# One product for mask and running sums in the SSD scan, the first norm moved between the SSD output products, ten up products ahead of the scan

**Profile.** How to read it: one execution, slowest core, us unless ns; L and a number is a source line. 1 busy time by engine, 2 the same in 40 slices (tenths; PEclk the granted TensorE clock), 3 DMA queues, 4 the chain that set the end, 5 groups by cost and what they waited for, 6 DMA issues and landing times.

```text
span 3057.9 us, 58969 instructions; the slowest of 8 cores (3046.7 to 3057.9 us)
## 1 busy us (share of the span) xinstructions
PE 2754.4 (90%) x17500; PEld 1419.2 (46%) x17810; DVE 1778.6 (58%) x3836; ACT 1487.5 (49%) x4060; POOL 1157.7 (38%) x1570
## 2 busy tenths in 40 slices
PE   3967779999999999999999999999999999998977
PEld 2434434555445544455445544455445544454433
DVE  4645628674387537775387536775387636764231
ACT  2545516654266534665266534665266534664231
POOL 1036631354504562155503562154503562154501
PEclk9976689999999999999999999999999999999989
DMA  9987485796553355433553345433553354343534
GB/s 194 229 158 150 111 200 179 175 213 174 195 187 132 130 185 186 151 121 125 194 185 132 132 163 202 146 132 117 197 190 132 132 165 180 119 155 135 186 135 142
DMA packets 83285, 494.23 MB, mean 162 GB/s; under 512 B 10256, under 2 KB 10768, under 8 KB 34960
## 3 DMA queue, kind: packets, MB, share of 16 engines
q1 hardware_dynamic: 75312, 435.32, 41.7%
q0 software_dynamic: 7664, 55.12, 11.4%
HBM read 466.59 MB, written 79.45 MB: 179 GB/s over the span
## 4 chain that ended last, share of the span: by engine, by line
PE 60%; DVE 12%; DMA 11%; issue 10%; ACT 5%; POOL 1%; SPq 0%; DVEq 0%; ACTq 0%; POOLq 0%
PE psf L498 36%; PE psf L737 13%; DMA yp<-s_xb 2%; DMA wb_xbc<-s_wsl 2%; DMA s_wsl<-wb_gat 2%; DMA s_wsl<-w_xbc 2%; PE psf L790 1%; DVE s_HD L1468 1%; PE psf L788 1%; DMA s_wsl<-w_ada 1%; PE psf L649 1%; DVE s_VT L1264 1%; DMA s_wsl<-wb_so 1%; DVE s_xn L1248 1%; DVE s_bc L1479 1%
## 5 line engine op out<-in xcount | busy, mean ns | idle before, releaser
L498 PE MATMUL psf<-s_uT,s_wsl 128*128 128x512 bf16 x3493 | 798.8, 385 | 78.9 <-DVE s_bc L1481 28.1
L498 PEld LDWEIGHTS psf<-s_uT,s_wsl 128*128 128x128 bf16 x3584 | 349.2, 99 | 507.5 <-issue 117.4
L498 PE MATMUL psf<-s_VT,s_wsl 128*128 128x512 bf16 x1964 | 466.1, 380 | 7.2 <-DVE s_VT L1264 2.8
L737 PE MATMUL psf<-s_wsl,s_HD 128*128 128x512 bf16 x1977 | 468.4, 380 | 3.9 <-issue 0.9
L1185 ACT ACTIVATE s_E<-psf,s_da 128x128 f32<-128x128 f32 x1024 | 291.9, 368 | 228.4 <-PE psf L790 225.7
L1851 POOL TENSOR_TENSOR s_xg<-s_xs_all,s_wts 128x256 bf16<-128x256 bf16 x256 | 162.3, 634 | 611.5 <-DVE s_wts L1624 611.1
L1873 POOL TENSOR_TENSOR s_zs_all<-s_ybf,s_zs_all 128x256 bf16<-128x256 bf16 x256 | 176.8, 691 | 504.3 <-DVE s_ybf L1657 504.1
L1638 DVE TENSOR_TENSOR s_Mg<-s_E,psf 128x512 bf16<-128x512 f32 (+1 forms) x264 | 176.5, 668 | 253.0 <-ACT s_E L1185 251.2
L498 PEld LDWEIGHTS psf<-s_VT,s_wsl 128*128 128x128 bf16 x2048 | 194.3, 98 | 201.3 <-issue 7.5
L737 PEld LDWEIGHTS psf<-s_wsl,s_HD 128*128 128x128 bf16 x2048 | 196.1, 98 | 196.1 <-issue 2.4
L1017 ACT ACTIVATE s_HD<-psf,s_colp 128x512 f32<-128x512 f32 x256 | 195.5, 783 | 182.8 <-PE psf L498 137.3
(11 more groups left out here) (277 smaller groups left out, 4309.4 us busy)
## 6 DMA issues: line engine op xcount, KB each, us to landing
s_wsl<-wb_xbc SPq DMA_DIRECT2D x56, 1024.0 KB, 5.6
s_wsl<-wb_up SPq DMA_DIRECT2D x56, 1024.0 KB, 4.8
s_wsl<-wb_dn SPq DMA_DIRECT2D x56, 1024.0 KB, 4.9
s_xb<-xp SPq DMA_DIRECT2D x64, 512.0 KB, 4.5
s_wsl<-wb_z SPq DMA_DIRECT2D x28, 1024.0 KB, 5.5
s_wsl<-wb_gat SPq DMA_DIRECT2D x28, 1024.0 KB, 6.2
s_wsl<-wb_so SPq DMA_DIRECT2D x28, 1024.0 KB, 7.7
x_scr<-s_xb SPq DMA_DIRECT2D x32, 512.0 KB, 6.9
```

The costliest lines, as they stand in the source:

```text
L498: inst = e.matmul(out, lhsT=l, rhs=r, start=(i == 0), stop=(i == n - 1))
L737: inst = e.matmul(bank[j][0:nt, 0:512], lhsT=HD_[:, fc, o:o + nt], rhs=state["W"][:, kk, :], start=(fc == 0), stop=(fc == 31))
```

**Old kernel.**

| | before |
|---|---|
| median of 3 runs | 3063.8 us (3063.34 to 3066.0) |
| the profiled execution's time, its span | 3058.95 us, 3057.9 us |
| the cores' spans | 3046.7 to 3057.9 us |
| granted TensorE clock, mean | 0.960 to 0.964 |
| busy: TensorE, VectorE, ScalarE, GpSimd | 90%, 58%, 49%, 38% |
| moved by DMA | 494.23 MB, mean 162 GB/s |

**Task.**

```python
u = rms_norm(x, g_pre_mix) * (1 + sc1) + sh1          # the first norm
...
a_cs = jnp.cumsum((dt * a).reshape(b, nc, cl, G, J), axis=2)
seg = a_cs[:, :, :, None] - a_cs[:, :, None, :]
causal = jnp.tril(jnp.ones((cl, cl), dtype=bool))[None, None, :, :, None, None]
decay = jnp.exp(jnp.where(causal, seg, -jnp.inf))
cb = jnp.einsum('bclgn,bcsgn->bclsg', cr, br)
y_diag = jnp.einsum('bclsg,bclsgj,bcsgjp->bclgjp', cb, decay, xr)
...
x = x + gt1 * rms_norm(mix, g_post_mix)
v = rms_norm(x, g_pre_mlp) * (1 + sc2) + sh2
hdn = jnp.square(jax.nn.relu(v @ w_up))
x = x + gt2 * rms_norm(hdn @ w_down, g_post_mlp)
```

**Patch.** Mask and running sums become one product of 512 columns: `segw` (a shifted identity whose rows 125 to 127 are ones) against `segr`, which holds the mask in rows 0 to 124 and, in rows 125 to 127, the three parts of the running sums of the item's four heads; a second product of 8 columns adds the mask's last rows. Those three rows are written to a scratch in DRAM once per tile and brought back for each item by a small DMA, on ScalarE's queue. The first norm of tile T+1 moves from the scan of tile T to the gates and output of tile T, between the SSD output products, and its rows of x are loaded there. `NPRE` becomes 10. The residual rows stay in their buffer until the last sum, and the scratch copy of them is gone.

```diff
+    segw = sb([128, 128], BF16, "segw")
+    mneg2 = sb([128, 2], BF16, "mneg2")
+    segr = ring(2, [128, 4, 128], BF16, "segr")
...
-    NPRE = 4
+    NPRE = 10
...
-    xseq = [("n", tiles[T], j) for T in range(min(2, NT)) for j in range(len(tiles[T].subs))]
+    xseq = [("n", tiles[0], j) for j in range(len(tiles[0].subs))]
     for t, t1, t2 in steps():
         if t is not None:
+            if t1 is not None:
+                xseq += [("n", t1, j) for j in range(len(t1.subs))]
             xseq += [("r", t, j) for j in range(len(t.subs))]
-            if t2 is not None:
-                xseq += [("n", t2, j) for j in range(len(t2.subs))]
-            xseq += [("f", t, j) for j in range(len(t.subs))]
     xidx = {(k_, t_.ti, j_): n for n, (k_, t_, j_) in enumerate(xseq)}
...
+    N1T_AT = {1: 0, 2: 1, 4: 2, 5: 3}
+    N1_SCALE_AT = {0: 0, 1: 1, 2: 2, 3: 3}
+    N1_EVICT_AT = {2: 0, 3: 1, 5: 2, 6: 3}
...
+                    if t1 is not None and dc in N1T_AT:
+                        norm_transposes(t1, N1T_AT[dc], "n1t", "xn1")
...
                 b = bank_at(5, ("seg", T, k), ("E", T, k))
-                pe.wait_ge(S["Pt"], at("Pt", q.ti))
+                pe.wait_ge(S[f"rows{k % 2}"], rows_landed[(T, k)])
                 bv = b[0:nt, 0:512].rearrange("p (h l) -> p h l", l=128)[:, :, 0:nt]
-                e.matmul(bv, lhsT=ident_b[0:nt, 0:nt], rhs=maskneg[0:nt, 0:nt].unsqueeze(1).broadcast_to([nt, 4, nt]), start=True, stop=False)
-                for hh in range(4):
-                    inst = e.matmul(b[0:nt, hh * 128:hh * 128 + nt], lhsT=possel[:, g * 4 + hh:g * 4 + hh + 1].broadcast_to([96, nt]),
-                                    rhs=q.Pt[:, j * 128:j * 128 + nt], start=False, stop=(hh == 3))
+                whole = nt == 128
+                inst = e.matmul(bv, lhsT=segw[:, 0:nt], rhs=segr[k % 2][:, :, 0:nt], start=True, stop=not whole)
+                if whole:
+                    inst = e.matmul(bv[:, :, 125:127], lhsT=ident_b[:], rhs=mneg2[:].unsqueeze(1).broadcast_to([128, 4, 2]), start=False, stop=True)
                 inst.then_inc(S["seg"], mark("seg", T, k))
...
+            for j in range(len(t1.subs)) if t1 is not None else ():
+                norm_stats(t1, j, 1)
...
+                act.wait_ge(S["Pt"], at("Pt", Q_))
+                if q is smp:
+                    e.dma_start(out=sumsS_scr.rearrange("p h l -> (p h) l"), in_=q.Pt).then_inc(S["sums"], 16)
+                else:
+                    e.dma_start(out=sums_scr.rearrange("j p h l -> (p h) j l"), in_=q.Pt.rearrange("p (j l) -> p j l", l=128)).then_inc(S["sums"], 16)
             for u in pre[2:]:
                 unit(t, u)
...
+            def rows_in(k):
+
+                q, j, g = t1.items[k]
+                if k >= 2:
+                    act.wait_ge(S["seg"], at("seg", T, k - 2))
+                elif T:
+                    act.wait_ge(S["seg"], at("seg", T - 1, lk0))
+                if q is smp:
+                    src, dst = sumsS_scr[:, 4 * g:4 * g + 4, :], segr[k % 2][125:128, :, 0:DEC]
+                else:
+                    src, dst = sums_scr[j, :, 4 * g:4 * g + 4, :], segr[k % 2][125:128, :, :]
+                e.dma_start(out=dst, in_=src).then_inc(S[f"rows{k % 2}"], 16)
+
             K = len(t1.items)
+            act.wait_ge(S["sums"], 16 * (T + 2))
+            act.wait_ge(S["pi"], at("pi", "segr"))
+            for k in range(2):
+                rows_in(k)
             for i in range(K + 2):
                 if i < K:
                     q = t1.items[i][0]
...
                         cs = slice(hh * 128, hh * 128 + n_)
                         inst = e.activation(out=Er[i % 2][0:n_, cs], in_=bank[5][0:n_, cs], func=AF.Exp, bias=q.nb[0:n_, j, 4 * g + hh:4 * g + hh + 1])
                     inst.then_inc(S["E"], mark("E", T, i))
+                if i + 2 < K:
+                    rows_in(i + 2)
...
+                if t1 is not None:
+                    if dc in N1_EVICT_AT:
+                        norm1_evict(t1, N1_EVICT_AT[dc])
+                    if dc in N1_SCALE_AT:
+                        norm_scale(t1, N1_SCALE_AT[dc], "xn1")
...
+        e.memset(segr[0][:], 0.0)
+        e.memset(segr[1][:], 0.0).then_inc(S["pi"], mark("pi", "segr0"))
+        pool.wait_ge(S["pi"], at("pi", "segr0"))
+        for r in range(2):
+            inst = e.affine_select(out=segr[r][:], in_=segr[r][:], pattern=[[0, 4], [1, 128]], compare_op=ALU.is_ge, fill=-1.0e30, base=-1,
+                                   channel_multiplier=-1)
+        inst.then_inc(S["pi"], mark("pi", "segr"))
+        e.affine_select(out=segw[:], in_=ones_f[:], pattern=[[1, 128]], compare_op=ALU.is_equal, fill=0.0, base=-1,
+                        channel_multiplier=-1).then_inc(S["pi"], mark("pi", "segw0"))
+        pool.wait_ge(S["pi"], at("pi", "segw0"))
+        e.affine_select(out=segw[:], in_=segw[:], pattern=[[0, 128]], compare_op=ALU.is_ge, fill=1.0, base=124,
+                        channel_multiplier=-1).then_inc(S["pi"], mark("pi", "segw1"))
+        pool.wait_ge(S["pi"], at("pi", "segw1"))
+        e.affine_select(out=segw[:, 126:128], in_=segw[:, 126:128], pattern=[[0, 2]], compare_op=ALU.is_ge, fill=1.0, base=123,
+                        channel_multiplier=-1).then_inc(S["pi"], mark("pi", "segw"))
...
-            row = xb("f", t, j)
+            row = xb("r", t, j)
             pool.wait_ge(S["fm0"], at("fm0", T, j))
-            x_loaded(pool, "f", t, j)
+            pool.wait_ge(S["x2"], at("x2", T, j))
+            pool.wait_ge(S["xn2"], at("xn2", T, j))
...
+            e.dma_start(out=y_rows(t, j), in_=xbuf[slot][0:nt, :]).then_inc(S[f"xst{slot}"], 16)
...
                 w_next(4)
-                x_upto("r", t, 0)
                 sp.wait_ge(S["y"], at("y", t.ti, t.lk))
                 sp.wait_ge(S["wpc"], 16)
                 e.dma_start(out=wpool.rearrange("p a b -> p (a b)"), in_=wb_pool).then_inc(S["wp"], 16)
                 if t.ti:
                     w_next(1)
-                x_upto("r", t, 1)
+                x_upto("n", t1, 0)
+                x_upto("n", t1, 1)
                 sp.wait_ge(S["st"], at("st", t.ti, t.lk))
                 for i in range(2):
                     sp.wait_ge(S[f"gst{i}"], 32)
                 e.dma_start(out=G1, in_=gs_scr[0]).then_inc(S["lG1"], 16)
                 if t.ti:
                     w_next(1)
+                x_upto("n", t1, 2)
+                x_upto("n", t1, 3)
+                w_next(4)
+                x_upto("r", t, 1)
+                if t.ti:
+                    w_next(1)
                 x_upto("r", t, 2)
-                w_next(2)
+                if t.ti:
+                    w_next(1)
                 x_upto("r", t, 3)
```

More of the change, by code:

```diff
@@ L156, in build_once @@
     gs_scr = dscr("gs_scr", [2, 128, D], F32)
-    x2_scr = dscr("x2_scr", [NP_TOK, D], F32)
+    sums_scr = dscr("sums_scr", [NSUB, 3, NH, 128])
+    sumsS_scr = dscr("sumsS_scr", [3, NH, DEC])
     ident_b = sb([128, 128], BF16, "ident_b")
@@ L161, in build_once @@
     U_f = sb([128, 128], F32, "U_f")
-    maskneg = sb([128, 128], BF16, "maskneg")
-    possel = sb([96, 32], BF16, "possel")
+    segw = sb([128, 128], BF16, "segw")
+    mneg2 = sb([128, 2], BF16, "mneg2")
+    segr = ring(2, [128, 4, 128], BF16, "segr")
     colp = sb([128, NCOL], F32, "colp")
@@ L199, in build_once @@
     ybfr = ring(2, [128, 256], BF16, "ybf")
-    Pt = sb([96, 512], BF16, "Pt")
     hist = sb([128, 32, 3], F32, "hist")
@@ L244, in build_once @@
     njunk = [Er[i][:].bitcast(BF16) for i in range(2)]
-    iot, cmin, selt = t256[:, 0:16], t256[:, 16:80].rearrange("p (a b) -> p a b", b=16), t256[0:96, 96:128]
+    iot, cmin = t256[:, 0:16], t256[:, 16:80].rearrange("p (a b) -> p a b", b=16)
+    Pt = Er[1][0:96, :].bitcast(BF16)[:, 0:512]
     screp = G2[:, 0:512].bitcast(BF16).rearrange("p (a b) -> p a b", b=128)
@@ L294, in build_once @@
         t.k_of = {(q.ti, j, g): k for k, (q, j, g) in enumerate(t.items)}
+    rows_landed, n_rows = {}, [0, 0]
+    for t in tiles:
+        for k in range(len(t.items)):
+            n_rows[k % 2] += 1
+            rows_landed[(t.ti, k)] = 16 * n_rows[k % 2]
     def pt(q, a, w):
@@ L311, in y_rows @@
         return yp_d[r:r + t.subs[j], :]
-    def x2_rows(t, j):
-        return x2_scr[t.row0 + t.offs[j]:t.row0 + t.offs[j] + t.subs[j], :]
     def steps():
@@ L433, in s_sum_src @@
         return s_t if n == 3 else s_sq
-    def n1_at(t, t2, i, phase):
-        m = i - (21 if t is None else 0)
-        return m // 3 if t2 is not None and m >= 0 and m % 3 == phase and m // 3 < len(t2.subs) else None
     def head_at(t, i):
         return HEAD[(i - 2) // 3] if t is None and i >= 2 and (i - 2) % 3 == 0 and (i - 2) // 3 < len(HEAD) else None
+    N1T_AT = {1: 0, 2: 1, 4: 2, 5: 3}
+    N1_SCALE_AT = {0: 0, 1: 1, 2: 2, 3: 3}
+    N1_EVICT_AT = {2: 0, 3: 1, 5: 2, 6: 3}
     n_gat0 = fresh[("gat", 0)]
@@ L554, in gate_features, with gates_and_output @@
```

(40 more changed lines are left out.)

**After the run.** New time over old: 1.0324, so slower.

The changed kernel is slower: the ratio of its runs to those of the kernel before is 1.0324, with a 95% interval of 1.0277 to 1.0372. The profiled execution took 3149.1 us, with a span of 3148.1 us, against 3058.95 and 3057.9 us. Runs in which one die ran at a lower clock throughout are left out of the ratio.

A forecast was written before the change was run, and what follows sets the result against it. TensorE was taken to bound the kernel in the scans of tiles 1 to 7. The sum was 3064 - 45 + 20 + 42 - 8 + 3 = 3076 us, range 3036 to 3100.

The forecast's parts named there:

- the row loads ahead of the output weights: Gates and output stage: next tile's row loads, each behind a store of y, delay output weights; 7 us in 6 tiles, 42 us.
- the wait for the first rows of a scan: Scan start: rows issued only after ten up evictions; 0.60 us plus 2.2 us, 2.8 us in each of 7 tiles, 20 us.
- the last tile: Last tile: has no row loads for a next norm, so it gains perhaps 8 us.
- the net gain in the scans: Scans of tiles 1 to 7: 45 us saved on products, 20 us lost at the starts; a gain of 25 us.
- The rival named for the other side: Stores of y and output weights arrive in time, no 42 us: about 3034 us; chance 0.33 for faster by over 0.2%.
- The saving of the products, 45 us: Scans of tiles 1 to 7: mask and picking products fall from 0.44 us by 0.20 us in each of 7 x 32 items.
- The small product: Items of the scans: the added product of 8 columns was estimated at 0.03 us.
- the estimate of 2.2 us: Scan start: time of a tiny DMA bringing the first rows, part of the 2.8 us stall.
- The first scan: First tile's scan: nothing counted for saved products, as TensorE has idle time there; its start loses 3 us.

**Why the prediction was wrong.**

3076 us with a range up to 3100 us was forecast; the profiled execution took 3149.1 us. Slower was the right direction, and two places were named rightly: the row loads ahead of the output weights, and the wait for the first rows of a scan. The sizes, the last tile and the net gain in the scans were wrong. The rival named for the other side, 3034 us, lies outside the stated range, which began at 3036 us.

**The main cause of the outcome is the new order of SyncE's issues in the gates and output stage.** The store of each finished row of y, its landing and the next row load now stand behind the wait for a free weight slot and ahead of all SSD output weights. TensorE waits for weights, and runs at the lower of its two clock levels (1.2 instead of 2.4 GHz) after it. With the old order put back and the same bytes moved, the span fell from 3148.1 to 3078.2 us, and the gates stage from 56.7 to 47.4 us, its length before the change (47.6 us). With the norm's move and this order alone, without the new product, the gates stage took 58.1 us, and seven of the eight cores had spans of 3107 to 3122 us (the eighth, whose last MLP ran at a lower clock, 3156.4 us). This order costs 70 us. The other 20 us are the rest of the change together: the one product with its rows and the ten up products, and nothing else, made the span 46 us longer than the kernel before (3103.7 us), and moving the norm under the old order gave 25 us back.

**The step that failed: "I estimate 7 us in each of 6 tiles, 42 us".** This was the estimate for the row loads, each behind a store of y, ahead of the output weights. It measured 12.4 us in each of 6 tiles, 74 us: 9.1 us in the gates, 3.3 us in the output products (1.8 us of these are the norm's transposes that moved there). The prediction counted only the fourth store ahead of the output weights. It left out the first store, which moved from 11.5 to 19.1 us into tile 2's stage because it stands behind a slot wait, so that the last gate weights came late as well: in that tile TensorE waited 8.2 us for them and 2.7 us for the output weights. With only the first store put back ahead of the slot wait the span was 25 us shorter, with only two output weights put back ahead of the fourth store 21 us, with both 70 us. It also left out that a wait is paid twice. In tile 3 the waits for weights grew by 3.8 us (8.8 for 5.0 us), the matmuls after them took 4.0 us more at the lower clock (40 took 11.11 for 8.79 us, 16 took 5.30 for 3.62 us), and the transposes moved there take 1.8 us: 9.6 of the 10.0 us that its two stages grew. The Trainium skill, "TensorE: Matmul & The Clock Gate", section "HAM oscillation — how this bites in real kernels", describes the same pattern: a wait for the next slice of weights lets the clock fall, and the work after it starts at the lower rate. By that rule a wait costs more than its length, and the trace agrees, with the granted clock at 0.59 in the 8 us around the end of the wait of 5 us.

**The last tile was to gain 8 us and lost 8 us** (108.0 for 99.9 us). It has no row loads for a next norm, as said, but its stores of y now stand behind four output weights, which took SyncE from 2919.9 to 2942.1 us in slot waits, and the output projection's weights queue up behind the stores: TensorE waited 4.8 us for them, and its next 14 products took 6.13 us, for 3.19 us before, at the lower clock:

```profile
2977.56 6.13 PE L621 MATMUL psf<-s_wsl,s_VT 128*128 128x512 bf16 x14 [4.79 <-DMA s_wsl<-wb_wo]
```

With the old order there the stage took 100.6 us. The loss of 8 us is that of the slowest core; in the median of the eight it is 3 us (102.3 for 99.8 us).

**The saving of the products, 45 us, was nearly right and didn't arrive.** Tile 4's 32 items spent 14.4 us on mask and picking products before, from product start to product start, and spend 9.2 us on the two products now: 5.2 us in this tile, 37 us in all seven. The small product takes 28 ns in the median, as estimated; some waits follow it. But the scans with their starts take 158.9 us per tile for 158.1 us, although 1.8 us of norm transposes also left them. TensorE's waits in these seven scans grew from 45 to 86 us. The first items' rows of running sums, which come by small DMAs, are 17.7 us of that. In 33.1 us (9.7 before) the transposes of the gated outputs wait for VectorE to free their bank. And 12.6 us (0.3 before), in seven waits at the scans' starts, are of up products for ScalarE's eviction of the last transposes, while 7.5 us of waits for VectorE at the same place are gone. The waits for the eviction come with the norm's move: the kernel with that move and the new order alone has the same 12.6 us. The waits for the bank come with the product and the ten up products: they are 30.6 us in the kernel that has these alone, and 11.2 us in the one with the norm's move alone. Whether it is the product or the ten up products stays open, as no run has only one of them; both shorten the items, the up products by more (10.4 us a tile for 5.2 us). The lower clock took a share too: after 1.93 us of wait at the start of tile 3's scan 16 up products took 5.30 us, for 3.61 us at the full clock. The prediction booked the whole saving, as if TensorE's order stayed nearly without gaps when its items got shorter.

**The wait at the start of a scan, 2.8 us in each of 7 tiles, came out near.** It measured 2.5 us in the mean of the seven (1.6 to 3.3 us, 17.7 us together). With the first two row DMAs issued four evictions earlier it was gone in all seven. From the issue of the rows to the product it is 2.6 us, against the estimate of 2.2 us. The Trainium skill, "DMA: Bandwidth & Descriptors", section "Anatomy of one DMA — SWDGE (gpsimd) path", gives some 2.0 us as the fixed part of the time of a DMA that GpSimd issues, whatever its size. Here ScalarE issues them; for two of 3 KB, one behind the other, the trace is within 0.6 us of that.

**The first scan was to lose 3 us and lost 14 us** (7 us in the median of the eight cores): it has no up products to hide the way through DRAM, and TensorE waits 14.9 us for the sample's first rows, as ScalarE issues them only after both groups' sums have landed in DRAM, and 13.4 us more, in six waits, for rows of the prompt. **What was not forecast at all** are 10 us gained ahead of it (165.5 for 175.6 us). In the medians of the eight cores this stretch takes 163.8 to 166.4 us in every kernel that has the norm's move, 174.2 us in the one with the product and without the move, and 174.5 us in the kernel before. So the gain comes with the move, which takes the second tile's row loads out of that stretch.

The sum of the misses: +32 us in the gates and output stage, +16 us in the last tile, about +31 us in the scans of tiles 1 to 7 (a gain of 25 us was forecast, a loss of 6 us came), +11 us in the first scan, -10 us ahead of it, -2 us in the rest, and -6 us between the median of 3063.8 us, on which the forecast stands, and the profiled span of 3057.9 us, on which these sums stand. That leads from 3076 to 3148 us.

**What to carry to other kernels.**

Where one engine issues all transfers in program order, price a moved load by what stands behind it: write down the time at which each later weight leaves, not only the one next to it, and look for waits on a free slot that something independent (here a store of finished rows) can pass. A wait of TensorE of about two microseconds or more can be followed by a stretch at the lower clock, which cost 1.7 to 2.9 us more where it followed a wait for weights here, so count its length and what the next matmuls lose. And products removed from a tight interleave paid nothing here, as TensorE came to wait for the other engines' hand-overs between them instead; take the spacing of dependent instructions from the timeline before booking the saving.

**What the runs showed of the hardware.**

The clock's fall didn't go by the length of the wait alone. In the kernel before, 40 gate products after a wait of 2.02 us took 8.79 us, the time at full clock; in the kernel with the old order put back, 48 gate products after a wait of 2.33 us took 12.20 us, where 10.52 us is full speed:

```profile
1125.42 8.79 PE L498 MATMUL psf<-s_uT,s_wsl 128*128 128x512 bf16 x40 [2.02 <-DMA s_wsl<-wb_gat]
```

```profile
1107.32 12.20 PE L500 MATMUL psf<-s_uT,s_wsl 128*128 128x512 bf16 x48 [2.33 <-DMA s_wsl<-wb_gat]
```

In the changed kernel the same wait of 1.93 us, for the same eviction at a scan's start, was followed by a clock of 0.67 in tile 3 (16 up products in 5.30 us, 1303.3 to 1308.5) and by 1.00 in tile 4 (16 in 3.61 us, 1663.0 to 1666.5). So waits of one length were followed by full clock once and by the lower level once; the waits of 2.7 us and more that are shown here were all followed by it where gate or output products came next. After the wait of 2.73 us at the start of tile 4's scan it stayed at full (1.00 from 1680 to 1700 us).

In the changed kernel a DMA of three rows costs ScalarE's queue 0.24 us to issue, 264 of them 63 us of its queue in the run, and in the scans of tiles 1 to 7 TensorE waited for one only at the first item.
